# A hybrid attention and convolution layer on one core: weight splits and loads at the start of the convolution stage, and a prompt copy, moved to other places in the program

## The chip, the cores and the metric

The kernel runs on one core of a Trainium2 chip. The metric is the time of one execution on the device in microseconds. The engines are named TensorE (PE), VectorE (DVE), ScalarE (ACT), GpSimd (POOL) and SyncE (SP, which here only issues DMAs).

## The reference, cut to what matters

One layer takes 2048 latent tokens ("sample") with a cache of 128 context tokens, and 128 tokens of a prompt that share the weights.

```python
h = _rms(x, norm_w) * (1 + scale) + shift
z = h @ w_in                       # 1024 -> 8 x 512
q, k, v, g_att, cb, cc, ch, g_conv = jnp.split(z, idx, axis=-1)
q = _rms(q, q_norm_w); k = _rms(k, k_norm_w)          # and rotary for the sample
# differential attention: 4 heads, two maps of 64 each
a = softmax(q0 k0) - lam * softmax(q1 k1);  att = a @ v
att = _rms(att, subln_w) * (1.0 - lam_init) * silu(g_att)
conv = cb * _short_conv(cc * ch, conv_w, conv_b) * silu(g_conv)
y = x + gate * (concat([att, conv]) @ w_out)
```

Everything is float32. The kernel makes each large product in three passes over a high and a low half of both operands (high by high, high by low, low by high).

## The kernel before, in words

The program is written engine by engine; every dependence is a semaphore, and each engine does its instructions in the order of its text. The stages are: modulation and the normalised input `hT`; the values `v`; queries and keys (four heads of ten *units*: five column groups `tg` for the key, five for the query, 448 columns each and 384 in the last); the convolution stage (four slices `f`, five groups `tg`, five *products* `s` in each, for the attention gate, the convolution gate, cb, cc and ch); attention (64 *steps*, in which four pieces `p` of scores are made, with the transposes and the value products of earlier steps between them); and the output product. The prompt's own small attention lies between the first attention steps.

A product takes 24 matmuls of one *weight chunk* (128 output columns) and writes one of five PSUM banks in turn. The 32 chunks come in one stream. SP loads chunk c into one of two buffers `raw` (`load_w`), ScalarE copies it to the high half of a slot of `w`, which also rounds it, and counts `w_hi`; VectorE subtracts that from `raw` for the low half and counts `w_lo` (both in functions `w_split`). TensorE waits for `w_lo` ahead of a chunk's first use; `load_w` waits for it before a buffer is used again. `w` has five slots. Keys use slot 4, queries slot 0; `CV_SLOT` and `CV_RAW` deal slots and buffers to the five products of the convolution.

In the query and key stage VectorE does for each unit a reciprocal, a multiply that frees the bank (`z_used`), and a shuffle; GpSimd does two products with the rotary tables (the first counts `p_t1`), their sum (`zr_ready`) and the subtraction for the low half (`q_lo`); ScalarE does a square, a root and the high half (`q_hi`, two units behind); SP stores both halves (`q_stored`) one unit after the other, in its one queue with the loads. In this stage the last head is the last round of a loop (`Fori`) on ScalarE, VectorE, GpSimd and TensorE; on SP it is written out.

In the prompt's attention TensorE transposes behind step 2 (`prompt_transposes`, counts `pr_mm`), ScalarE copies the result to `atp` (`prompt_hi`, counts `pr_a`), TensorE multiplies it by the values behind step 3 (`prompt_product`), ScalarE copies that to `pro` (`prompt_out`), and step 4 on TensorE starts when that is done, as it uses the same bank.

Of the kernel before, what the change touches and what calls it, by code (L numbers as in the profile page):

```python
# [37 lines left out]
H = 4  # L38
# [15 lines left out]
QK_UNITS = 2 * NG  # L54
# [25 lines left out]
def hymba_layer(nc, a):  # L80
# [8 lines left out]
    with ctx:  # L89
# [243 lines left out]
        ALL = CV0 + H * CV_UNITS  # L333
        CHUNKS = 32
        QKC, CVC = 4, 12
        CV_SLOT = [4, 1, 2, 3, 0]
        CV_RAW = [0, 1, 0, 1, 0]

        def f32(ap):
# [16 lines left out]
        def _(sp):  # L356
            def load_w(c, buf):
                sp.dma_start(raw[:, buf], a["w_in"][c]).then_inc(s_raw[buf], 16)  # L358
# [77 lines left out]
            for h in range(H):  # L436
                for u in range(QK_UNITS):
                    c0, n = GROUPS[u % NG]
                    if u == 2:
                        sp.wait_ge(w_lo, 6 + 2 * h)  # L440
                        load_w(7 + 2 * h, 1)
                    if u == 7:
                        sp.wait_ge(w_lo, 7 + 2 * h)
                        load_w(8 + 2 * h, 0)
                    sp.wait_ge(q_hi, QK_UNITS * h + u + 1)
                    if u == NG - 1:

                        sp.dma_start(a["new_k"][h], qt1[u % 2][:, SPLIT:n]).then_inc(aux_stored, 16)
                    sp.wait_ge(q_lo, QK_UNITS * h + u + 1)
                    dst = spill["k"] if u < NG else spill["q"]  # L450
                    for hl, src in ((0, qhi), (1, qlo)):
                        sp.dma_start(dst[h, hl, :, c0:c0 + n], src[u % 2][:, 0:n]).then_inc(q_stored[u % 2], 16)
# [48 lines left out]
            for f in range(H):  # L501
                c = CVC + CV * f
                for tg in range(NG):
                    c0, n = GROUPS[tg]
                    if tg == 0:
                        sp.wait_ge(w_lo, c + 2)
                        load_w(c + 3, 1)
                        sp.wait_ge(w_lo, c + 3)
                        load_w(c + 4, 0)
                        if f + 1 < H:  # L510
                            sp.wait_ge(w_lo, c + 5)
                            load_w(c + 5, 0)
                            load_w(c + 6, 1)
                    sp.wait_ge(z_used, CV0 + CV_UNITS * f + CV * tg + 1)
                    sp.dma_start(spill["ga"][f, :, c0:c0 + n], gs[:, 0:n]).then_inc(aux_stored, 16)
                    if tg == TG and f + 1 < H:
                        sp.wait_ge(w_lo, c + 6)
                        load_w(c + 7, 0)
                    if not (f == H - 1 and tg == TG):
                        store_conv(f, tg)  # L520
                    if f == H - 1 and tg < TG:

                        if tg == 0:
                            sp.wait_ge(stored, 32 + 32 * NG * f)
                            for i in range(2):
                                sp.wait_ge(v_stored[i], 16 * ((TILES + 1 - i) // 2))
                                sp.wait_ge(q_stored[i], 32 * H * QK_UNITS // 2)
                        sp.wait_ge(z_mm, CV0 + CV_UNITS * f + CV * (tg + 1))
                        first_keys(c0, c0 + n, c0, s_k0 if tg < TG - 1 else s_k)
                        if tg > 0:  # L530
                            load_q(tg - 1, 0, (tg - 1) * P)
                        if tg == 1:
                            sp.wait_ge(w_lo, CHUNKS)
                            load_prompt()
# [458 lines left out]
        def _(act):  # L993
# [110 lines left out]

            for u in range(QK_UNITS):
                qk_unit(0, u, root=u > 0, hi=u > 1)
            with act.Fori(1, H) as h:
                for u in range(QK_UNITS):
                    qk_unit(h, u)
            w_split(CVC + 1, 1, CV_SLOT[1], 6)  # L1110
            qk_unit(H, 0, sq=False)
            qk_unit(H, 1, sq=False, root=False)

            act.wait_ge(q_lo, H * QK_UNITS)

            def conv(f, last):
                for s in range(2, CV):
                    act.wait_ge(z_mm, CV0 + CV_UNITS * f - 4 + s)
                    w_split(0, CV_RAW[s], CV_SLOT[s], {2: 7 + 3 * f, 3: 7 + 2 * f, 4: 8 + 3 * f}[s])
                for tg in range(NG):  # L1120
# [70 lines left out]
            def step(it, t, sc=True, tr=True, tr_last=True, out=True, scale=True, after=False):  # L1191
                n = 4 * it + t
                b = t % 2
                for p in range(4):
# [31 lines left out]
                    if after and p == 0:  # L1226
                        for h in range(H):
                            square(0, h)
                if sc:
                    act.wait_ge(gm_done, n + 1)  # L1230
                    for m in range(2):
# [27 lines left out]
            for it in range(4):  # L1259
                for t in range(4):  # L1260
# [2 lines left out]
                    if n == 1:  # L1263
                        prompt_exp()
                    if n == 3:
                        prompt_hi()
                        prompt_out()
                    if n == 4:
                        act.wait_ge(aux_stored, 16 * (1 + H + H * NG + 1))
# [23 lines left out]
        def _(dve):  # L1293
# [109 lines left out]

            for u in range(QK_UNITS):
                qk_unit(0, u)
            with dve.Fori(1, H) as h:
                for u in range(QK_UNITS):
                    qk_unit(h, u)
            w_split(CVC + 1, 1, CV_SLOT[1])


            dve.wait_ge(q_lo, H * QK_UNITS)
# [45 lines left out]
            def conv(f, last):  # L1458

                dve.wait_ge(cvc, 4 + 6 * NG * f)  # L1460
                dve.tensor_copy(cw[:, 0:4], taps[:, bass.ds(4 * f, 4)]).then_inc(tapped, 1)
                for s in range(2, CV):
                    w_split(CVC + CV * f + s, CV_RAW[s], CV_SLOT[s])
                for tg in range(NG):
                    c0, n = GROUPS[tg]
# [297 lines left out]
```

## Time and profile before

| | us |
|---|---|
| median of three runs | 1779.68 |
| lowest, highest | 1773.22, 1779.86 |
| the profiled execution | 1778.94 |
| its span (first to last instruction) | 1776.8 |
| TensorE busy in the span | 1684.2 (95%) |
| VectorE, ScalarE, GpSimd busy | 1049.4, 787.1, 763.1 |

Times in rows and text are microseconds from the start of the span. A share of busy time is a mean over stages with different limits; what a wait costs is read at its place in the timeline. The profile's mean granted clock of TensorE is 0.983 of its full 2.4 GHz; the lower level is 1.2 GHz, 0.50 in the tables.

### The profile page before, as it was taken

Reading aid. Unit: us, or ns where it says so; the run is one execution under the profiler, and the core shown is the slowest. Engines: PE = TensorE matmul, PEld = TensorE weight load, DVE = VectorE, ACT = ScalarE, POOL = GpSimd, SP = SyncE. Lnnn points to the kernel's source line nnn. Section 1 sums busy time; section 2 is a strip of 40 time slices with the busy share of each in tenths; the row PEclk is TensorE's granted clock in tenths of the full one; section 3 lists DMA queues with packets and bytes.
Section 4 is the critical chain, followed back from the end, with each engine's and each line's share of the span. In section 5 each row is a group of like instructions: output and inputs, shape, how many; then the busy total and the mean of one; then the engine's idle time right before and its main releaser. Section 6 shows DMA issues by size and latency. Waiting matters only on the chain.

```text
span 1776.8 us, 25281 instructions
## 1 busy us (share of the span) xinstructions
PE 1684.2 (95%) x8526; PEld 1461.3 (82%) x8526; DVE 1049.4 (59%) x1397; ACT 787.1 (44%) x1655; POOL 763.1 (43%) x807
## 2 busy tenths in 40 slices
PE   3899999989999999999879999999999999999999
PEld 1688888879999999999757788888888888788889
DVE  2552888863242342322468987777777777665553
ACT  3562333331010010100268888888888888711110
POOL 0000888870000000000178998888888888800000
PEclk7899999999999999999989999999999999999999
DMA  9962223231020020013322222114101101254441
GB/s 357 282 215 97 93 98 105 93 127 57 32 88 31 30 89 28 30 63 99 109 62 88 69 69 71 33 30 86 54 30 35 58 30 44 74 198 166 166 153 46
DMA packets 132626, 163.69 MB, mean 92 GB/s; under 512 B 10592, under 2 KB 121184, under 8 KB 131680
## 3 DMA queue, kind: packets, MB, share of 16 engines
q1 hardware_dynamic: 127440, 158.61, 27.7%
q10 hardware_dynamic: 5136, 4.46, 0.7%
q8 instruction: 27, 0.44, 0.1%
q14 instruction: 23, 0.19, 0.0%
HBM read 112.95 MB, written 50.07 MB: 92 GB/s over the span
## 4 chain that ended last, share of the span: by engine, by line
PE 79%; DVE 9%; issue 4%; DMA 3%; ACT 2%; SPq 2%; POOL 1%; ACTq 1%; DVEq 0%; POOLq 0%
PE ps L721 41%; PE ps L875 11%; PE ps L968 11%; PE ps L864 10%; PE ps L856 4%; DVE stt L1579 4%; DVE e L1561 3%; PE ps L785 2%; DMA scr<-in_xtok 1%; DMA scr<-in_xT 1%; ACT e L1214 1%; PE ps L948 1%; DVE stt L1612 1%; SPq L371 0%; SPq L358 0%
## 5 line engine op out<-in xcount | busy, mean ns | idle before, releaser
L721 PE MATMUL ps<-hT,w 128*128 128x448 f32 (+1 forms) x3360 | 691.5, 365 | 7.5 <-DVE w L1318 7.5
L721 PEld LDWEIGHTS ps<-hT,w 128*128 128x128 f32 x3360 | 623.3, 188 | 69.1 <-issue 19.8
L1579 DVE TENSOR_REDUCE stt<-ps 128x1 f32<-128x1024 f32 x256 | 312.4, 1220 | 127.9 <-PE ps L875 125.7
L875 PE MATMUL ps<-kb,qb 128*128 (+1 forms) x1280 | 333.8, 391 | 31.9 <-ACT e L1214 23.8
L1214 ACT ACTIVATE e<-ps,stt 128x1024 f32<-128x1024 f32 x256 | 285.5, 1115 | 127.1 <-DVE stt L1579 125.4
L864 PE MATMUL ps<-at,vb 128*128 128x256 f32 x1088 | 272.2, 381 | 3.7 <-ACT atto L1171 3.7
L875 PEld LDWEIGHTS ps<-kb,qb 128*128 128x128 f32 x1280 | 205.3, 192 | 71.0 <-issue 21.3
L677 POOL TENSOR_TENSOR stt<-stt,lamc 128x2 f32<-128x2 f32 x64 | 12.5, 195 | 568.2 <-DVE stt L1604 568.2
L864 PEld LDWEIGHTS ps<-at,vb 128*128 128x128 f32 x1088 | 204.0, 190 | 41.8 <-issue 3.8
L683 POOL TENSOR_TENSOR e<-e,stt 128x512 f32<-128x512 f32 (+1 forms) x192 | 211.0, 1099 | 5.0
L1125 ACT ACTIVATE scr<-ps 128x448 f32<-128x448 f32 (+1 forms) x40 | 20.9, 532 | 356.7 <-PE ps L721 356.6
L686 POOL TENSOR_TENSOR e<-e,stt 128x512 f32<-128x512 f32 (+1 forms) x192 | 178.0, 927 | 0.0
L692 POOL TENSOR_TENSOR e<-e 128x512 f32<-128x512 f32 (+1 forms) x128 | 178.0, 1411 | 0.0
L856 PE MATMUL ps<-cst,e 128*128 128x128 f32 x1088 | 166.6, 274 | 0.9 <-ACT at L1163 0.7
L856 PEld LDWEIGHTS ps<-cst,e 128*128 128x128 f32 x1088 | 136.4, 142 | 30.7 <-issue 1.1
L1389 DVE RECIPROCAL qx<-qx 128x448 f32<-128x448 f32 (+1 forms) x40 | 114.8, 2870 | 54.3 <-ACT qx L1090 54.2
L646 POOL TENSOR_TENSOR qx<-qx,scr 128x448 f32<-128x448 f32 (+1 forms) x40 | 45.8, 1145 | 203.5 <-DVE qx L1393 201.4
L1163 ACT ACTIVATE at<-ps 128x512 f32<-128x512 f32 (+1 forms) x256 | 124.1, 512 | 14.2 <-PE ps L856 13.9
L721 PE MATMUL ps<-w,hT 128*128 128x512 f32 x408 | 100.0, 404 | 16.9 <-DVE hT L1365 16.9
L1561 DVE SCALAR_TENSOR_TENSOR e<-e,stt 128x1024 f32<-128x1024 f32 x64 | 109.5, 1711 | 3.9 <-ACT e L1188 3.9
L721 PEld LDWEIGHTS ps<-w,hT 128*128 128x128 f32 x408 | 78.7, 195 | 35.3 <-DVE hT L1365 17.2
L968 PE MATMUL ps<-mixa,wo 128*128 128x448 f32 (+1 forms) x480 | 103.9, 366 | 3.3 <-DVE mixa L1646 3.3
(123 smaller groups left out, 1589.1 us busy)
## 6 DMA issues: line engine op xcount, KB each, us to landing
raw<-in_w_in SPq DMA_DIRECT2D x32, 512.0 KB, 4.0
qb<-spill_q SPq DMA_DIRECT2D x256, 64.0 KB, 2.3
scr<-in_xtok SPq DMA_DIRECT2D x8, 1024.0 KB, 8.1
wad<-in_w_ada SPq DMA_DIRECT2D x4, 2048.0 KB, 17.1
scr<-in_xT SPq DMA_DIRECT2D x8, 1024.0 KB, 6.3
spill_k<-scr SPq DMA_DIRECT2D x32, 224.0 KB, 2.2
spill_q<-scr SPq DMA_DIRECT2D x32, 224.0 KB, 2.2
mixc<-spill_cv SPq DMA_DIRECT2D x8, 896.0 KB, 9.0
```

What stands on the lines that cost most here:

```text
L683: pool.tensor_tensor(e1[:, b, k0:k1], e1[:, b, k0:k1], stt[:, b, 7, 3 + c:4 + c].to_broadcast([P, k1 - k0]), ALU.mult)\
L686: pool.tensor_tensor(e0[:, t, k0:k1], e0[:, t, k0:k1], stt[:, b, 7, c:c + 1].to_broadcast([P, k1 - k0]), ALU.mult)\
L692: add = pool.tensor_tensor(e0[:, t, k0:k1], e0[:, t, k0:k1], e1[:, b, k0:k1], ALU.add)
L721: mm = pe.matmul(out, slot_of(l, j), rhs_of(r, j), start=(i == 0 and j == 0), stop=(i == 2 and j == DJ - 1))
L856: mm = pe.transpose(trbank(g)[:, i * P:(i + 1) * P], e0[:, t, (j0 + i) * P:(j0 + i + 1) * P], ident)
L864: mm = pe.matmul(ps[:, 7, b * 2 * P:(b + 1) * 2 * P], vb[:, js[i]], at[:, b, js[i], :], start=(half == 0 and i == 0), stop=(half == 1 and ...
L875: mm = pe.matmul(out[:, c0 - k0:c1 - k0], qb[:, t, ver, m], keys, start=(ver == 0), stop=(ver == 1))
L968: mm = pe.matmul(ps[:, k % 4, 0:n], wo[:, o, l, j + H * (1 - half)], part[:, r, j, 0:n], start=(half == 0 and i == 0 and j == 0), stop=(ha ...
L1163: act.activation(at[:, t // 2, j0:j0 + cnt, (t % 2) * P:(t % 2 + 1) * P], trbank(g).rearrange("p (j q) -> p j q", j=cnt), ACT.Copy).then_i ...
L1214: act.activation(dst[:, c * 1024:(c + 1) * 1024], ps[:, 2 * c:2 * c + 2, :].rearrange("p c n -> p (c n)"), ACT.Exp, bias=stt[:, b, 0, 3 * ...
L1561: dve.scalar_tensor_tensor(e0[:, t, k0:k1], e0[:, t, k0:k1], stt[:, t % 2, 7, 0:1], e1[:, t % 2, k0:k1], ALU.mult, ALU.add).then_inc(a_rea ...
L1579: dve.tensor_reduce(stt[:, b, 0, 3 * m + c:3 * m + c + 1], ps[:, 2 * c:2 * c + 2, :].rearrange("p c n -> p (c n)"), AX.X, ALU.max, negate= ...
```

## The change

Four parts, in the last head of the query and key stage, the first slice of the convolution stage, and step 3 of attention.

* `CV_SLOT` deals other slots: the third, fourth and fifth product use slots 0, 2 and 3 (before: 2, 3 and 0).
* ScalarE and VectorE leave the loop a round earlier and have the last head written out. The split of chunk 13 (`CVC + 1`) stands behind unit 7 instead of behind unit 9 and the loop; that of chunk 14 behind unit 8 on VectorE, and on ScalarE behind all units' first parts; those of 15 and 16 ahead of the convolution's first group: VectorE has them in front of its wait for the last stores, with a wait of their own for the last unit's first GpSimd product and shuffle. Before, 14 to 16 were all split inside the convolution's first slice, behind that wait.
* SP issues the load of chunk 14 at u=5 instead of u=7, and those of 15 and 16 at u=6 and u=7 instead of behind the last head's stores.
* `prompt_hi` on ScalarE stands in step 3 behind the copy of p=2, instead of behind step 3.

```diff
-        CV_SLOT = [4, 1, 2, 3, 0]
+        CV_SLOT = [4, 1, 0, 2, 3]
...
-                    if u == 7:
+                    if u == (7 if h < H - 1 else 5):
                         sp.wait_ge(w_lo, 7 + 2 * h)
                         load_w(8 + 2 * h, 0)
+                    if h == H - 1 and u == 6:
+                        sp.wait_ge(w_lo, CVC + 2)
+                        load_w(CVC + 3, 1)
+                    if h == H - 1 and u == 7:
+                        sp.wait_ge(w_lo, CVC + 3)
+                        load_w(CVC + 4, 0)
...
# ScalarE
-            with act.Fori(1, H) as h:
+            with act.Fori(1, H - 1) as h:
                 for u in range(QK_UNITS):
                     qk_unit(h, u)
-            w_split(CVC + 1, 1, CV_SLOT[1], 6)
+            for u in range(QK_UNITS):
+                qk_unit(H - 1, u)
+                if u == 7:
+                    w_split(CVC + 1, 1, CV_SLOT[1], 6)
+            act.wait_ge(z_mm, CV0)
+            w_split(CVC + 2, CV_RAW[2], CV_SLOT[2], 7)
             qk_unit(H, 0, sq=False)
+            act.wait_ge(z_used, CV0)
+            w_split(CVC + 3, CV_RAW[3], CV_SLOT[3], 7)
             qk_unit(H, 1, sq=False, root=False)
...
-                for s in range(2, CV):
+                for s in range(CV - 1 if isinstance(f, int) and f == 0 else 2, CV):
...
+                    if p == 2 and isinstance(n, int) and n == 3:
+                        prompt_hi()
...
                     if n == 3:
-                        prompt_hi()
                         prompt_out()
# VectorE
-            w_split(CVC + 1, 1, CV_SLOT[1])
+            for u in range(QK_UNITS):
+                qk_unit(H - 1, u)
+                if u == 7:
+                    w_split(CVC + 1, 1, CV_SLOT[1])
+                if u == 8:
+                    w_split(CVC + 2, CV_RAW[2], CV_SLOT[2])
+            dve.wait_ge(p_t1, 1 + H * QK_UNITS)
+            dve.wait_ge(sh_ready, H * QK_UNITS)
+            w_split(CVC + 3, CV_RAW[3], CV_SLOT[3])
+            w_split(CVC + 4, CV_RAW[4], CV_SLOT[4])
...
-                for s in range(2, CV):
+                for s in [] if isinstance(f, int) and f == 0 else range(2, CV):
```

VectorE at the end of the query and key stage, before, from the multiply of unit 9 to the convolution's first product (rows with `w<-raw,w` are splits, `REGISTER_ALU` and the branch are the loop's):

```order
L1393 SCALAR_TENSOR_TENSOR qx<-ps,qks,qx 128x384 [waits sh_ready,p_t1]
L1396 REGISTER_ALU [waits zr_ready]
L1397 COPY tick<-eps 128x1 [waits z_used]
L1398 STREAM_SHUFFLE qx<-qx 128x384
L1406 REGISTER_ALU
L1406 COMPARE_AND_BRANCH
L1318 TENSOR_TENSOR w<-raw,w 128x1024 [waits w_hi]
L1416 MEMSET scr 128x1 [waits q_stored1,q_stored0,q_lo]
L1416 MEMSET scr 128x1 x3
L1461 COPY cw<-small 128x4 [waits cvc]
L1318 TENSOR_TENSOR w<-raw,w 128x1024 [waits w_hi] x3
L1470 TENSOR_TENSOR scr<-ps,scr 128x448 [waits aux_stored,sig_ready]
```

The same engine in the changed kernel, from the split of chunk 13 behind unit 7 on, over unit 8 and unit 9 (reciprocal, multiply, a tiny copy and shuffle each):

```order
L1333 TENSOR_TENSOR w<-raw,w 128x1024 [waits w_hi]
L1404 RECIPROCAL qx<-qx 128x448 [waits std_ready]
L1408 SCALAR_TENSOR_TENSOR qx<-ps,qks,qx 128x448 [waits sh_ready,p_t1,rstd_ready]
L1412 COPY tick<-eps 128x1 [waits z_used,zr_ready]
L1413 STREAM_SHUFFLE qx<-qx 128x448
L1333 TENSOR_TENSOR w<-raw,w 128x1024 [waits w_hi]
L1404 RECIPROCAL qx<-qx 128x384 [waits std_ready]
L1408 SCALAR_TENSOR_TENSOR qx<-ps,qks,qx 128x384 [waits sh_ready,p_t1,rstd_ready]
L1412 COPY tick<-eps 128x1 [waits z_used,zr_ready]
L1413 STREAM_SHUFFLE qx<-qx 128x384
L1333 TENSOR_TENSOR w<-raw,w 128x1024 [waits w_hi,sh_ready,p_t1]
L1333 TENSOR_TENSOR w<-raw,w 128x1024 [waits w_hi]
```

The splits of chunks 13 and 14 now stand between units 7, 8 and 9, and those of 15 and 16 right behind unit 9, ahead of the memsets that wait for the stores (`q_stored`); before, one stood behind unit 9 and three behind that wait.

ScalarE at the same place, before (`w<-raw` is the high half of a chunk, `qx<-ps,eps` the root of unit 9, `scr<-qx` the high half of units 8 and 9; the last row is the first sigmoid of the convolution):

```order
L1001 ACTIVATE w<-raw 128x1024 [waits s_raw1]
L1090 ACTIVATE qx<-ps,eps 128x384 [waits z_used,sum_mm]
L1103 ACTIVATE scr<-qx 128x448 [waits q_stored0,zr_ready]
L1103 ACTIVATE scr<-qx 128x384 [waits q_stored1,zr_ready]
L1001 ACTIVATE w<-raw 128x1024 [waits s_raw0,z_mm,q_lo]
L1001 ACTIVATE w<-raw 128x1024 [waits s_raw1,z_mm]
L1001 ACTIVATE w<-raw 128x1024 [waits s_raw0,z_mm]
L1125 ACT_TABLE_LOAD [waits z_used]
L1125 ACTIVATE scr<-ps 128x448 [waits z_mm]
```

And in the changed kernel, from the high half of unit 7 on (the copy of chunk 13 stands further up, behind the high half of unit 5):

```order
L1110 ACTIVATE scr<-qx 128x448 [waits q_stored1,zr_ready]
L1008 ACTIVATE w<-raw 128x1024 [waits s_raw0,z_mm]
L1097 ACTIVATE qx<-ps,eps 128x384 [waits z_used,sum_mm]
L1110 ACTIVATE scr<-qx 128x448 [waits q_stored0,zr_ready]
L1008 ACTIVATE w<-raw 128x1024 [waits s_raw1,z_used]
L1110 ACTIVATE scr<-qx 128x384 [waits q_stored1,zr_ready]
L1008 ACTIVATE w<-raw 128x1024 [waits s_raw0,z_mm,q_lo]
L1139 ACT_TABLE_LOAD [waits z_used]
L1139 ACTIVATE scr<-ps 128x448 [waits z_mm]
```

The copies of chunks 14 and 15 now stand between the last high halves; that of chunk 16 alone keeps the wait for all low halves (`q_lo`).

ScalarE in attention step 3, before, from the exponential of piece p=2 on (`e1` and `e0` are rows of exponentials, `at` the copied transposes):

```order
L1214 ACTIVATE e1,stt<-ps,stt 128x1024 [waits a_ready,mx_done]
L1163 ACTIVATE at<-ps 128x4x128 [waits t_mm]
L1203 ACTIVATE e0,stt<-ps,stt 128x128 [waits a1_ready,mxc_done]
L1203 ACTIVATE e1,stt<-ps,stt 128x128
L1214 ACTIVATE e1,stt<-ps,stt 128x1024 [waits mx_done]
L1232 ACTIVATE stt<-stt 128x3 [waits gm_done]
L1232 ACTIVATE stt<-stt 128x3
L1144 ACTIVATE atp<-ps 128x512 [waits pr_mm]
L1148 ACTIVATE pro<-ps 128x512 [waits pr_mm]
```

And in the changed kernel:

```order
L1228 ACTIVATE e1,stt<-ps,stt 128x1024 [waits a_ready,mx_done]
L1177 ACTIVATE at<-ps 128x4x128 [waits t_mm]
L1158 ACTIVATE atp<-ps 128x512 [waits pr_mm]
L1217 ACTIVATE e0,stt<-ps,stt 128x128 [waits a1_ready,mxc_done]
L1217 ACTIVATE e1,stt<-ps,stt 128x128
L1228 ACTIVATE e1,stt<-ps,stt 128x1024 [waits mx_done]
L1248 ACTIVATE stt<-stt 128x3 [waits gm_done]
L1248 ACTIVATE stt<-stt 128x3
L1162 ACTIVATE pro<-ps 128x512 [waits pr_mm]
```

The copy to `atp` has passed the two exponentials of the context (`128x128`), that of piece p=3 and the two small ones.

## Rows read from the trace of the kernel before

**Rows 1.** Waits of TensorE: for whom; us in total, times, longest

```profile
PE ps L721 <- DVE w L1318: 7.5, 2, 5.2
```

**Rows 2.** Timeline of TensorE, convolution's start: start, length, what, [idle before, releaser]

```profile
379.93 5.42 PE L721 MATMUL ps<-hT,w 128*128 128x448 f32 x24
390.57 7.31 PE L721 MATMUL ps<-hT,w 128*128 128x448 f32 x24 [5.23 <-DVE w L1318]
400.15 468.65 PE L721 MATMUL ps<-hT,w 128*128 128x448 f32 x2352 [2.26 <-DVE w L1318]
```

**Rows 3.** Windows there: busy by engine (instructions), then PEclk, DMA share, GB/s

```profile
395.00:396.00 1.00, 1.00 (x6) 0.91 (x5) 0.00 (x0) 0.51 (x1) 0.46 (x1) 0.86 0.60 220
...
401.00:402.00 1.00, 1.00 (x7) 0.93 (x6) 0.35 (x1) 0.61 (x1) 0.00 (x0) 1.00 0.89 332
```

**Rows 4.** Timeline of ScalarE, same place

```profile
383.26 0.58 ACT L1103 ACTIVATE scr<-qx 128x448 fp32r<-128x448 f32 x1 [2.94 <-POOL qx L651]
...
395.49 1.06 ACT L1001 ACTIVATE w<-raw 128x1024 fp32r<-128x1024 f32 x1 [1.53 <-POOL scr L657]
...
419.90 0.55 ACT L1125 ACTIVATE scr<-ps 128x448 f32<-128x448 f32 x1 [13.39 <-PE ps L721]
424.77 0.54 ACT L1125 ACTIVATE scr<-ps 128x448 f32<-128x448 f32 x1 [4.32 <-PE ps L721]
```

**Rows 5.** Timeline of VectorE, same place

```profile
374.21 1.63 DVE L1318 TENSOR_TENSOR w<-raw,w 128x1024 fp32r<-128x1024 f32 x1
...
380.35 2.95 DVE L1389 RECIPROCAL qx<-qx 128x448 f32<-128x448 f32 x1
383.50 0.68 DVE L1393 SCALAR_TENSOR_TENSOR qx<-ps,qks,qx 128x448 f32<-128x448 f32 x1 [0.19 <-DVE qx L1389]
...
385.29 2.55 DVE L1389 RECIPROCAL qx<-qx 128x384 f32<-128x384 f32 x1 [0.32 <-ACT qx L1090]
...
398.46 0.15 DVE L1416 MEMSET scr<- 128x1 f32 x4 [8.02 <-DMA spill_q<-scr]
```

**Rows 6.** Timeline of GpSimd, same place

```profile
374.73 2.14 POOL L648 TENSOR_TENSOR qx<-qx,scr 128x448 f32<-128x448 f32 x1
...
380.76 1.16 POOL L648 TENSOR_TENSOR qx<-qx,scr 128x448 f32<-128x448 f32 x1
...
389.27 2.03 POOL L646 TENSOR_TENSOR qx<-qx,scr 128x384 f32<-128x384 f32 x1 [0.17 <-POOL scr L657]
...
393.36 2.10 POOL L657 TENSOR_TENSOR scr<-qx,scr 128x448 fp32r<-128x448 f32 x2
```

**Rows 7.** SP's timeline, and the DMA view from 300 to 425 (size, us to landing)

```profile
385.25 0.46 SPq L358 DMA_DIRECT2D raw<-in_w_in  x1
...
raw<-in_w_in SPq DMA_DIRECT2D x8, 512.0 KB, 3.9
```

**Rows 8.** Timeline of TensorE behind attention step 3

```profile
916.31 2.07 PE L838 MATMUL ps<-atp,vp 128*128 128x128 f32 x8 [4.43 <-ACT atp L1144]
919.07 2.07 PE L875 MATMUL ps<-kb,qb 128*128 128x512 f32 x4 [0.69 <-ACT pro L1148]
```

**Rows 9.** Timeline of ScalarE, same place

```profile
912.15 0.60 ACT L1163 ACTIVATE at<-ps 128x512 f32<-128x512 f32 x1
912.62 0.38 ACT L1203 ACTIVATE e<-ps,stt 128x128 f32<-128x128 f32 x1
...
914.20 1.11 ACT L1214 ACTIVATE e<-ps,stt 128x1024 f32<-128x1024 f32 x1 [0.75 <-DVE stt L1579]
...
915.68 0.58 ACT L1144 ACTIVATE atp<-ps 128x512 f32<-128x512 f32 x1
```

**Rows 10.** Window in step 4, columns as in Rows 3

```profile
924.00:925.00 1.00, 1.00 (x8) 0.82 (x7) 1.00 (x1) 0.30 (x1) 0.92 (x2) 0.83 0.00 0
```

**Rows 11.** Timeline of VectorE in step 4

```profile
921.18 1.23 DVE L1579 TENSOR_REDUCE stt<-ps 128x1 f32<-128x1024 f32 x1 [6.75 <-PE ps L875]
```

**Rows 12.** Waits of TensorE from 925 us to the end

```profile
PE ps L875 <- ACT e L1214: 15.5, 29, 0.6
```

More of the change, by code:

```diff
@@ L505, in _ @@
                     if tg == 0:
[L506 to L509, printed above, removed]
+                        if f > 0:
+                            sp.wait_ge(w_lo, c + 2)
+                            load_w(c + 3, 1)
+                            sp.wait_ge(w_lo, c + 3)
+                            load_w(c + 4, 0)
                         if f + 1 < H:
@@ L1405, in _ @@
                 qk_unit(0, u)
-            with dve.Fori(1, H) as h:
+            with dve.Fori(1, H - 1) as h:
                 for u in range(QK_UNITS):
                     qk_unit(h, u)
-            w_split(CVC + 1, 1, CV_SLOT[1])
+            for u in range(QK_UNITS):
[8 more added lines that the diff above has]
+            w_split(CVC + 4, CV_RAW[4], CV_SLOT[4])
             dve.wait_ge(q_lo, H * QK_UNITS)
```

## The prediction

> **What bounds the kernel now.** The waits of TensorE come first, since in the convolution stage it is the engine that never rests: from 400.15 us on 2352 matmuls follow one another for 468.65 us without a wait [rows 2], so that nothing there can absorb a gain or give more. Its list of waits has 7.5 us, in two waits, for a weight chunk that VectorE splits [rows 1]; the other place of the change, the prompt copy, comes further down. The timeline of TensorE shows where the two stand. Unit s=0 of the first convolution group starts at 379.93, s=1 stands 5.23 us and starts at 390.57, s=2 stands 2.26 us and starts at 400.15 [rows 2]. The long pause also cost clock: TensorE was granted 1.2 GHz behind it until about 395.3 (the mean of that microsecond is 0.86 of 2.4 GHz), which is why s=1 took 7.31 us [rows 2, 3]. Two units that follow one another without a wait are 4.87 us apart (ScalarE's sigmoids start right behind them, at 419.90 and 424.77 [rows 4]). So without any wait s=1 to s=4 would start at 384.80, 389.67, 394.54 and 399.41. Against 400.15 for s=2 that is a ceiling of 10.48 us, the lost clock included.
>
> **The convolution entry.** I number the ten query and key units of the last head 0 to 9, and the weight chunks by their place in the stream: 13 to 16 serve s=1 to s=4. Each is loaded, copied by ScalarE (high half, 1.06 us [rows 4]) and subtracted by VectorE (low half).
>
> Chunk 13 has lain in its buffer for long. Its split only moves: from behind unit 9 to behind unit 7, whose last instruction ends where the next reciprocal starts, 380.35 [rows 5]. A split beside GpSimd takes 1.63 us in its row (some 1.2 us alone), so it is done at 382.0, 2.8 us before 384.80.
>
> Chunk 14 is the one whose load counts. SP issued it at 385.25, behind the stores, and a load lands in 3.9 us [rows 7]. Now SP asks at u=5 for the split of chunk 12, done at 375.84 [rows 5]; it lands near 380. ScalarE copies it behind the high half of unit 7 (383.26 before [rows 4]). That comes 0.98 us later, for the price of contention: the GpSimd product beside a split took 2.14 us, a free one 1.16 us [rows 6]. So the copy ends at 383.26 + 0.58 + 0.98 + 1.06 = 385.9. VectorE's unit 8 is shifted by 1.63 us and ends at 386.6; the low half then takes until 388.2, 1.4 us before 389.67.
>
> Chunk 15 is loaded when 13 is split (382.0, landing near 386). Unit 9 on VectorE starts at 388.2; its reciprocal takes 2.55 us [rows 5], its multiply some 0.8 us more with the gap, so 391.6. GpSimd's first product of unit 9, for which the new wait asks, then runs 391.65 to 392.7, and ScalarE copies chunk 15 meanwhile. Low half: 392.7 to 394.3. Needed 394.54: just in time.
>
> Chunk 16 is held by the old wait for all low halves of the queries (`q_lo`). GpSimd ended them at 393.36 + 2.10 = 395.46, from a unit 9 begun at 389.27 [rows 6]; it now begins at 391.65, so 397.85. Copy and subtraction (1.06 and some 1.2 us) end at 400.2, 0.8 us after 399.41. This is what is late next. Behind it VectorE waits for the last stores (8.02 us before [rows 5]); they land near 401 and the first result of the convolution is due when its bank is needed again, at 405, so nothing more is lost.
>
> The entry thus gives 10.5 - 0.8 = 9.7 us. Bounds: no contention, no wait left, 10.5 us; the GpSimd chain three products (some 3 us) later than I have it, 6.7 us. I take 9.7, since the contention is in rows for just this pairing. The Trainium skill ("SBUF — State Buffer", section "Who interferes with whom") says more than the row: VectorE and GpSimd take a shared port pair as an exclusive lock, and the loser stands for the whole of the other's instruction. By that each of three splits would hold GpSimd for all of its 1.2 us instead of 0.98, an estimate of 0.7 us more on the last wait, and a sum of 1765.9 us; the trace agrees with a lock in kind, and its 0.98 us is used.
>
> The slots only change places: slot 0 is free when the last query unit has been multiplied, before s=0 starts at 379.93, and the copy into it comes at 384.8. The unrolled last head adds rows for ScalarE and VectorE and no work; ScalarE has idle time to cover it (2.94 us before one instruction [rows 4]), and TensorE runs without waits through this stretch. On SP the three loads pass stores of units 5 to 9. At u=6 SP stands until 382.0 and at u=7 until 388.2, while the stores behind these waits wait for GpSimd's low halves of units 6 and 7 anyway. The first of these ends 2.14 us and two products of 1.16 us behind 380.76 [rows 6], with a gap near 385.3; the second just before unit 9 begins, 391.5: cover of 3.3 us each.
>
> **The prompt copy.** After step 3 TensorE has nothing until 916.31: it waits 4.43 us for `atp`, multiplies at 1.2 GHz for 2.07 us, waits 0.69 us for `pro`, and starts step 4 at 919.07 [rows 8]. ScalarE had copied `atp` only at 915.68, behind two softmax activations for the context, an exponential and two small ones [rows 9], though the transposes that it copies stand ahead of step 3 on TensorE. In its new place, behind the copy at 912.15, it runs from about 912.7 to 913.3. The context exponentials move from 912.62 to 913.2, ending near 914.0, and the exponential behind them started at 914.20 because VectorE's maximum ended then [rows 9]: the cost is nothing. TensorE multiplies from 913.3 to 914.4; `pro` runs where `atp` ran, 915.7 to 916.3, and step 4 starts at 916.3. That is 2.7 us.
>
> What returns of the clock is open. It came back at about 924.3 (924 to 925 shows 0.83 [rows 10]), so step 4 ran 5.2 us at half clock and at most 2.6 us of it can return. Two pauses of 1.4 and 2.0 us now stand in place of 4.43. A pause of 5.23 us took the clock; one of 2.26 us did not (1.00 from 401 to 402), with 7 us of work ahead of it [rows 2, 3]. Both ends stay in the range; I take half, 1.3 us.
>
> **The sum.** 9.7 + 2.7 + 1.3 = 13.7 us off the profiled execution's 1778.94 us: 1765.2. That execution lies 0.74 us under the median of the three runs (1779.68), so I say 1765.5. A measurement of this kernel tells about 0.5% (8.9 us) from no change, so faster means under 1770.8.
>
> **The rivals.** (a) The forecast, 10.5 to 15.7 us gained (1763 to 1768): 0.62. (b) The wait re-forms: the chain VectorE, GpSimd, `q_lo`, chunk 16 comes out some 3 to 4 us longer, so that s=3 and s=4 stand for 3 to 4 us together, and the clock does not return at the prompt: 6 + 2.7 = 8.7 us, 1770.2. For it speaks that chunk 15 has 0.2 us in hand and that both engines are full there; against it, that every duration is a row of the same pairing. 0.20, a third of it below 1770.8 by more than the runs vary. (c) The loads do not pass: the load of chunk 14 is held as before by stores, or its split by the ScalarE queue, so that only the first wait goes (5.23 us plus the 2.4 us of clock in s=1), and the prompt's gain is lost to VectorE, which is late with its maxima in steps 4 and 5: 7.6 us or less, 1771 to 1779. Against: 375.84 is a time in the trace. 0.11. (d) Slower. While TensorE stands at the prompt, the other engines catch up: VectorE had 6.75 us of rest there [rows 11]. If step 4 begins with their backlog, TensorE's scores wait once more in every step for the exponential that frees their bank; from 925 us on they did so 29 times for 15.5 us, 0.53 us each [rows 12]. With 60 steps left that is up to 32 us: 1778.9 - 13.7 + 32 = 1797. It decides from 26 such waits, where it has eaten the whole gain. Against it: of the 6.75 us some 2 us are still left in the new order. 0.07.
>
> **How the numbers follow.** Faster by over 0.5%: 0.62 + 0.07 of (b) + 0.03 of (c) = 0.72. Within: 0.13 + 0.08 + 0.02 = 0.23. Slower: 0.05. The range reaches from the full ceiling with the spread of the runs (the fastest of three lay 6.5 us under the median), 1759, to the upper part of (b) and the start of (c), 1773.
>
> **What would show it.** Right: the waits for split weights fall from 7.5 to about 1 us, with one left ahead of s=4; the convolution's s=2 starts near 389.7 and keeps full clock; the load of chunk 14 is issued near 376; `atp` runs near 912.7 on the old clock of events (some 9.7 us earlier in the new trace), and the wait for it is 1.4 us, that for `pro` 2 us. Wrong: a wait of 2 us or more ahead of s=3 or s=4, a clock of 1.2 GHz there, SP standing past the low half of unit 7, or more than 40 waits of the scores for the exponential.

## The result, and the profile after

| | before | after |
|---|---|---|
| median (lowest to highest), us | 1777.37 (1773.22 to 1782.08) | 1768.77 (1763.58 to 1772.72) |
| ratio to before, 95% interval | | 0.9947 (0.9934 to 0.9960) |
| span of the profiled execution | 1776.8 | 1767.0 |

The change makes the kernel faster by 0.53% (0.40 to 0.66%), some 9.4 us (7.1 to 11.7). That is clear of no change; whether it is over the 0.5% that I named as measurable, the interval does not settle. (The two medians of the table alone give 0.9952, which lies in it.) The forecast was 13.7 us. The median lies in the range, and the sum was some 4 us too large. I read the trace of the changed kernel in the order of the sum.

**The entry.** TensorE's waits, those of the two places (line, releaser: us in total, times, longest). There is no longer a row for `w` at all; [rows 1] had 7.5 us in two waits. The first row belongs to rival (d).

```profile
PE ps L882 <- ACT e L1228: 22.1, 34, 2.7
...
PE ps L882 <- ACT pro L1162: 1.9, 1, 1.9
PE ps L845 <- ACT atp L1158: 1.4, 1, 1.4
```

The timeline of TensorE (start, us, instructions, idle time before and its releaser). From s=0 at 380.56 the matmuls run on past the end of this view; with its end set to 390.7 it has the 48 of s=0 and s=1 (second row), and the first matmul of s=2 starts at 390.78. Here [rows 2] had two pauses. The last two rows are the prompt's product and the first of step 4, which answer to [rows 8].

```profile
380.56 50.68 PE L728 MATMUL ps<-hT,w 128*128 128x448 f32 x243
...
380.56 10.38 PE L728 MATMUL ps<-hT,w 128*128 128x448 f32 x48
...
907.47 1.16 PE L845 MATMUL ps<-atp,vp 128*128 128x128 f32 x8 [1.42 <-ACT atp L1158]
910.50 2.07 PE L882 MATMUL ps<-kb,qb 128*128 128x512 f32 x4 [1.87 <-ACT pro L1162]
```

The windows of the two places (length, busy time and instructions of each engine, granted clock, DMA). The entry keeps the whole clock, which [rows 3] had only just got back at 395 to 396 (0.86); at the prompt it is 0.50 from 910 on.

```profile
380.00:390.00 10.00, 10.00 (x48) 8.79 (x48) 9.85 (x11) 2.69 (x5) 9.48 (x7) 1.00 0.51 172
390.00:400.00 10.00, 10.00 (x50) 9.09 (x49) 5.05 (x7) 4.39 (x5) 7.41 (x7) 1.00 0.43 158
400.00:410.00 10.00, 10.00 (x51) 9.07 (x49) 6.57 (x17) 1.10 (x3) 0.00 (x0) 1.00 0.37 128
909.00:910.00 1.00, 0.00 (x0) 0.00 (x0) 0.00 (x0) 1.00 (x5) 1.00 (x2) 0.68 0.00 0
910.00:916.00 6.00, 5.50 (x16) 4.33 (x17) 2.84 (x6) 2.30 (x5) 1.41 (x4) 0.50 0.16 45
916.00:917.00 1.00, 1.00 (x10) 1.00 (x9) 0.60 (x1) 0.36 (x1) 1.00 (x2) 0.91 0.00 0
```

The timeline of VectorE has the four splits (chunks 13 to 16) and the wait for the last stores behind them.

```profile
380.65 1.56 DVE L1333 TENSOR_TENSOR w<-raw,w 128x1024 fp32r<-128x1024 f32 x1
...
386.54 1.57 DVE L1333 TENSOR_TENSOR w<-raw,w 128x1024 fp32r<-128x1024 f32 x1
...
392.74 2.02 DVE L1333 TENSOR_TENSOR w<-raw,w 128x1024 fp32r<-128x1024 f32 x1 [0.73 <-POOL qx L653]
398.85 1.23 DVE L1333 TENSOR_TENSOR w<-raw,w 128x1024 fp32r<-128x1024 f32 x1 [4.08 <-ACT w L1008]
400.57 0.15 DVE L1440 MEMSET scr<- 128x1 f32 x4 [0.50 <-DMA spill_q<-scr]
```

They end at 382.21, 388.11, 394.76 and 400.08; the working had 382.0, 388.2, 394.3 and 400.2. As s=0 itself starts at 380.56 and not at 379.93, each is 0.2 to 0.75 us earlier than in the working when counted from s=0. The wait for the stores, 8.02 us in [rows 5], is 0.50 us.

The timelines of SP (loads of chunks 14 to 16), of GpSimd (a product beside a split, and the unit-9 pair that ends `q_lo`) and of ScalarE (the copy of chunk 16, then the first two sigmoids that follow one another) show the chain:

```profile
376.36 0.33 SPq L358 DMA_DIRECT2D raw<-in_w_in  x1
...
382.24 0.33 SPq L358 DMA_DIRECT2D raw<-in_w_in  x1
...
388.14 0.33 SPq L358 DMA_DIRECT2D raw<-in_w_in  x1
```

```profile
381.08 2.13 POOL L655 TENSOR_TENSOR qx<-qx,scr 128x448 f32<-128x448 f32 x1
...
395.61 2.11 POOL L664 TENSOR_TENSOR scr<-qx,scr 128x448 fp32r<-128x448 f32 x2
```

```profile
397.76 1.06 ACT L1008 ACTIVATE w<-raw 128x1024 fp32r<-128x1024 f32 x1 [1.55 <-POOL scr L664]
...
410.82 0.55 ACT L1139 ACTIVATE scr<-ps 128x448 f32<-128x448 f32 x1 [9.71 <-PE ps L728]
415.78 0.55 ACT L1139 ACTIVATE scr<-ps 128x448 f32<-128x448 f32 x1 [4.41 <-PE ps L728]
...
906.80 0.61 ACT L1158 ACTIVATE atp<-ps 128x512 f32<-128x512 f32 x1
```

The load of chunk 14 goes out at 376.36 (376 forecast), chunk 16 is copied when GpSimd has ended `q_lo` at 397.72 (397.85 forecast), and its split ends at 400.08, 0.6 us before TensorE comes to s=4 (400.70). One row is not as in the working: the two sigmoids are 4.96 us apart. The same pair was 4.87 us apart before [rows 4]. TensorE stands nowhere here and has the whole clock, yet a product takes some 0.09 us longer.

**Where the 9.8 us between the two spans lie.** I cut both executions at the same places.

| stretch, us | before | after | gain |
|---|---|---|---|
| start to s=0 of the first slice | 379.93 | 380.56 | -0.63 |
| s=0 to s=2 | 20.22 | 10.22 | 10.00 |
| s=2 to the first scores | 469.36 | 470.96 | -1.60 |
| first scores to the end of step 3 on TensorE | 42.37 | 44.32 | -1.95 |
| end of step 3 to the start of step 4 | 7.19 | 4.44 | 2.75 |
| start of step 4 to the end | 857.73 | 856.50 | 1.23 |

The third row is the pace: in the first slice 18 products of 448 columns from s=2 on at some 0.09 us each make the 1.60 us. The fourth is clock: before, windows of 1 us show less than the whole clock, mostly 0.50, from 873 to 877 and from 897 to 901; after, from 865 to 872, 882 to 886 and 895 to 900. In the ten kernels profiled here, which are alike in these steps but for the place of one copy in step 3, that stretch took 42.0 to 45.9 us. The last row is mostly clock, too: behind step 4 it fell twice before (0.83 from 1540 to 1550, 0.79 from 1578 to 1586) and once after (0.79 from 1566 to 1574). One fall is worth some 1.7 us (an estimate: 0.17 of 10 us).

### The profile page after: what moved, and what is told of

The parts are those of the page before. It is cut to its first block, busy times and chain, and to the rows that moved or that the text cites. A ratio compares the mean times of both kernels' runs of the same rounds, so it can differ in the third digit from the quotient of the medians.

```text
span 1767.0 us, 25234 instructions
## 1 busy us (share of the span) xinstructions
PE 1684.5 (95%) x8526; PEld 1458.9 (83%) x8526; DVE 1050.7 (59%) x1397; ACT 787.3 (45%) x1655; POOL 765.0 (43%) x807
## 4 chain that ended last, share of the span: by engine, by line
PE 82%; DVE 8%; issue 3%; ACT 2%; DMA 2%; SPq 2%; ACTq 1%; DVEq 0%
PE ps L728 43%; PE ps L882 12%; PE ps L975 11%; PE ps L871 10%; PE ps L863 4%; DVE stt L1603 4%; DVE e L1585 3%; PE ps L792 2%; DMA scr<-in_xT 1%; ACT e L1228 1%; PE ps L955 1%; DVE stt L1636 1%; SPq L371 0%; DMA scr<-in_xtok 0%; SPq L358 0%
## 5 line engine op out<-in xcount | busy, mean ns | idle before, releaser
L882 PE MATMUL ps<-kb,qb 128*128 (+1 forms) x1280 | 336.0, 393 | 31.1 <-ACT e L1228 22.1
L975 PE MATMUL ps<-mixc,wo 128*128 128x448 f32 (+1 forms) x480 | 107.0, 372 | 0.0
```

The lines of the kernel that those rows point to most:

```text
L882: mm = pe.matmul(out[:, c0 - k0:c1 - k0], qb[:, t, ver, m], keys, start=(ver == 0), stop=(ver == 1))
L975: mm = pe.matmul(ps[:, k % 4, 0:n], wo[:, o, l, j + H * (1 - half)], part[:, r, j, 0:n], start=(half == 0 and i == 0 and j == 0), stop=(ha ...
```

## The experiments

The pace, the clock at the prompt, and what each part is worth were open. Theory A: how fast products follow one another is set by an earlier pause of TensorE, so the changed kernel loses pace because it no longer pauses. Its rival: something else of the change (the new slots, the other engines' traffic) slows the matmuls.

### The entry alone

```diff
# ScalarE
-                    if p == 2 and isinstance(n, int) and n == 3:
-                        prompt_hi()
...
                     if n == 3:
+                        prompt_hi()
                         prompt_out()
```

> The change without its prompt part: the copy to atp stands behind step 3 again. Theory A (the entry is worth less than its pauses, because TensorE keeps a slower pace when nothing interrupts it: 4.96 instead of 4.87 us for a product of 448 columns, some 18 products, 1.7 us): from the start of the convolution's s=0 to the first scores 481.2 us, against 489.6 in the kernel before, all products of the first slice at 4.96; in time 8.4 us less than before, ratio 0.9953. Theory B (the pace of the changed kernel was an accident of its one profiled execution): products at 4.87, 479.5 us, 10 us less, ratio 0.994. The wait for atp is back at 4 to 4.5 us in both. Steps 0 to 3 take 42.4 us if TensorE's clock falls there as in the kernel before, 44.3 if as in the changed one.

Measured: 1769.96 us, 0.9957 (0.9943 to 0.9972). From s=0 to the first scores it took 481.18 us, to the hundredth as in the changed kernel, and the pause for `atp` is 4.43 us again. The two sigmoids in its timeline of ScalarE are 4.96 us apart:

```profile
409.92 0.55 ACT L1139 ACTIVATE scr<-ps 128x448 f32<-128x448 f32 x1 [9.71 <-PE ps L728]
414.88 0.55 ACT L1139 ACTIVATE scr<-ps 128x448 f32<-128x448 f32 x1 [4.42 <-PE ps L728]
```

So the entry's part of the change is 0.43% (0.28 to 0.57%), some 7.6 us.

### The prompt copy alone

```diff
# ScalarE, in the kernel before
+                    if p == 2 and isinstance(n, int) and n == 3:
+                        prompt_hi()
...
                     if n == 3:
-                        prompt_hi()
                         prompt_out()
```

> The prompt part alone: all of the convolution's entry as before. Both theories: the pauses behind step 3 shrink by 2.7 us. If the clock is not lost there (as half of the prediction had it), step 4 comes back another 1 to 2.6 us, 4 to 5 us less than before, ratio 0.9975; if it falls again, as in the changed kernel (1.2 GHz from 909.7 to 916.1), 2.7 us, ratio 0.9985, which the runs' spread may hide. The two waits for split weights (5.2 and 2.3 us) and the pace of 4.87 us behind them are back.

Measured: 1777.3 us, 0.9989 (0.9975 to 1.0004), not told from no change. End of step 3 to step 4 took 4.44 us, 2.75 less than before, as in the changed kernel. The product of the two ratios, 0.9946, is that of the whole change: the parts add up. This profile has one surprise at the entry, which the edit does not touch (timeline of TensorE, then of ScalarE):

```profile
390.48 6.42 PE L721 MATMUL ps<-hT,w 128*128 128x448 f32 x24 [5.23 <-DVE w L1319]
400.12 31.13 PE L721 MATMUL ps<-hT,w 128*128 128x448 f32 x142 [3.22 <-DVE w L1319]
```

```profile
421.78 0.55 ACT L1125 ACTIVATE scr<-ps 128x448 f32<-128x448 f32 x1 [15.15 <-PE ps L721]
426.74 0.55 ACT L1125 ACTIVATE scr<-ps 128x448 f32<-128x448 f32 x1 [4.42 <-PE ps L721]
```

The clock came back sooner behind the first pause, so s=1 took 6.42 us and not 7.31, and the second pause is as much longer, because the chunk sets its end: 400.12 and 400.15. This pause of 3.22 us took the clock again (0.78 from 399 to 401, 0.58 from 401 to 404), and the products then went at 4.96 us. Behind the 2.26 us of [rows 2] it stayed at 1.00 and they went at 4.87.

### A pause put back ahead of s=1

TensorE waits ahead of s=1 for the split of the next chunk too.

```diff
-                            pe.wait_ge(w_lo, CVC + CV * f + s + 1)
+                            pe.wait_ge(w_lo, CVC + CV * f + s + 1 + (s == 1))
```

> The changed kernel, in which TensorE's s=1 of each convolution slice waits for the split of the next chunk as well (chunk 14 in the first slice, done at 388.1, while s=0 ends near 385.5): a pause of some 2.7 us where the changed kernel has none. Theory A (a pause with the clock kept sets the faster pace until the group of 384 columns): 19 products at 4.87 instead of 4.96 us give 1.8 us back, so s=0 to the first scores takes some 482.2 us, against 481.2 in the changed kernel; if the clock falls, the slow pace stays and it costs 3 to 6 us. Rival (the faster pace came from the old loads or slots): products at 4.96, 484 us.

Measured: 1779.93 us in one run (before on this chip: 1779.91 in the median), 494.14 us from s=0 to the first scores. My number for the whole is missed, since the added wait bites in all four slices. Timeline of TensorE, the first of the four pauses and the second:

```profile
387.73 43.58 PE L728 MATMUL ps<-hT,w 128*128 128x448 f32 x206 [2.34 <-DVE w L1333]
...
509.97 68.31 PE L728 MATMUL ps<-hT,w 128*128 128x448 f32 x328 [2.22 <-DVE w L1333]
```

They come to 9.5 us and each took clock: behind the first it was 0.73 from 387 to 390 and 0.71 from 390 to 393, at the others 0.73 from 513 to 516, 0.81 from 631 to 636 and 0.70 from 755 to 760. The sigmoids of the first slice, which the test was for, are back at the old pace (timeline of ScalarE):

```profile
413.91 0.55 ACT L1139 ACTIVATE scr<-ps 128x448 f32<-128x448 f32 x1 [13.36 <-PE ps L728]
418.78 0.55 ACT L1139 ACTIVATE scr<-ps 128x448 f32<-128x448 f32 x1 [4.32 <-PE ps L728]
```

In the second slice it was 4.86, in the third and fourth 4.96. New slots and splits stand here as in the changed kernel, so the rival falls for the first slice. Yet that slice had the fast pace ahead of its pause already (its s=0 takes 5.32 us, that of [rows 2] 5.42), and a pause did not bring the fast pace every time. Nor does the clock decide it, as I had expected: it fell behind all four.

### A short pause in each slice

At one place in each slice TensorE waits for the bank of the product just done rather than the bank that is due.

```diff
-                        pe.wait_ge(z_used, CV0 + CV_UNITS * f + CV * tg + s - 4)
+                        pe.wait_ge(z_used, CV0 + CV_UNITS * f + CV * tg + s - (0 if (tg, s) == (1, 0) else 4))
```

> The changed kernel, in which TensorE waits at the second group of each convolution slice until VectorE has taken all five products of the first group: a pause of some 0.8 us, four times. Theory A (a pause sets the faster pace until the last group): behind it 15 products of a slice take 4.87 instead of 4.96 us, so each pause of 0.8 us returns 1.4 us: 481.2 to some 478.8 us from s=0 to the first scores. Rival (the faster pace before came from something else in the first slice, loads or the slots, or needs a longer pause): products at 4.96, 3.2 us more, 484.4 us.

Measured: 1762.58 us, 0.9913 (0.9891 to 0.9935). Four pauses of 0.72 us stand in it, and the stretch from s=0 to the first scores is 1.75 us shorter than without them (expected: 2.4). The timeline of TensorE has the first, that of ScalarE the sigmoids behind it:

```profile
405.97 72.22 PE L728 MATMUL ps<-hT,w 128*128 128x448 f32 x355 [0.72 <-DVE scr L1508]
```

```profile
411.14 0.54 ACT L1139 ACTIVATE scr<-ps 128x448 f32<-128x448 f32 x1 [10.60 <-PE ps L728]
416.00 0.55 ACT L1139 ACTIVATE scr<-ps 128x448 f32<-128x448 f32 x1 [4.32 <-PE ps L728]
```

Products follow at 4.86 us until the group of 384 columns, in each of the four slices. Against the changed kernel, counted from s=0, the sigmoids are 0.88 us late behind the first pause, and 0.46 us early at the end of the slice: 1.34 us gained for 0.88. Only the pause was changed here, and the pace changed in all four slices: a pause can set it. The rest of this profile's gain lies elsewhere and is not the pause's: 2.3 us in steps 0 to 3, whose clock differs between all kernels, and 3.3 us behind the start of step 4, where the clock came back after some 3 us and not after 7, and did not fall again (1.00 from 1540 to 1600, where the changed kernel has the fall at 1566 to 1574). The ratio, too, is lower than the changed kernel's by 0.0034, some 6 us; no run shows what brings the 4 us beyond the pause.

### The prompt copy still earlier

`prompt_hi` one piece earlier, and TensorE waits for `pro` only ahead of its first value product in step 4, with scores and transposes in front.

```diff
# TensorE
                         if p == 1 - half:
+                            if isinstance(n, int) and n == S_PV:
+                                pe.wait_ge(pr_a, 3)
...
-                    if n == S_PV:
-                        pe.wait_ge(pr_a, 3)
# ScalarE
-                    if p == 2 and isinstance(n, int) and n == 3:
+                    if p == 1 and isinstance(n, int) and n == 3:
                         prompt_hi()
```

> The changed kernel, with the copy to atp one piece earlier (p=1 of step 3), and with TensorE's wait for pro moved from the start of step 4 to its first value product, ahead of which two pieces of scores and transposes stand. Both pauses (1.4 and 1.9 us) should go. Theory A (the clock falls behind step 3 because of these pauses): it stays, so 3.3 us for the pauses and 1 to 2.8 us for 5.6 us at half clock; 4 to 6 us less than the changed kernel, ratio to before 0.9915. Rival (step 4 is limited by ScalarE's exponentials of step 3, or the clock falls anyway): the wait turns into one for the exponential of p=3, and 0 to 3 us come back, ratio 0.993 to 0.9947.

Measured: 1763.55 us, 0.9917 (0.9895 to 0.9939). Both waits are gone; the timeline of TensorE and the windows show what that does to the clock:

```profile
910.03 1.15 PE L845 MATMUL ps<-atp,vp 128*128 128x128 f32 x8
911.21 1.17 PE L882 MATMUL ps<-kb,qb 128*128 128x512 f32 x4
912.30 0.77 PE L863 MATMUL ps<-cst,e 128*128 128x128 f32 x5
913.77 1.21 PE L882 MATMUL ps<-kb,qb 128*128 128x512 f32 x4 [0.71 <-ACT e L1228]
```

```profile
905.00:910.00 5.00, 4.25 (x24) 3.13 (x24) 3.92 (x8) 4.67 (x10) 4.17 (x6) 1.00 0.01 3
910.00:915.00 5.00, 4.26 (x24) 3.21 (x23) 4.82 (x8) 4.31 (x12) 4.71 (x5) 1.00 0.19 52
```

Step 3 to step 4 is 1.02 us and not 4.44, and from step 4 to the end 1.1 us fewer: 4.5 us. Its span, 1766.6, hides this, because this execution reached s=0 4.02 us later than the changed kernel's (384.58), in code that the edit does not touch. So the pauses of 1.4 and 1.9 us together kept the clock down, and the clock was there to be had. It gave back 1.1 us where half of the 5.7 us at half clock would be 2.8 (an estimate); TensorE now waits for ScalarE in step 4 (0.71 us in the last row of the timeline).

### The loads later in SP's queue

The changed kernel with SP's three loads at u=7, 8 and 9. That of chunk 14 is then where it was before; those of 15 and 16 stand later than in the changed kernel, but not behind all stores as before.

```diff
-                    if u == (7 if h < H - 1 else 5):
+                    if u == 7:
...
-                    if h == H - 1 and u == 6:
+                    if h == H - 1 and u == 8:
...
-                    if h == H - 1 and u == 7:
+                    if h == H - 1 and u == 9:
```

> The changed kernel with its three loads put back in SP's queue: chunk 14 at u=7, as before, 15 at u=8 and 16 at u=9 (13 to 16 are split at the new places). If the loads matter: chunk 14 lands near 390, its split ends near 393, 2.6 us after s=2 could start; 15 near 399 and 16 near 404.5 each come some 1 us late or just in time: TensorE stands 2.5 to 5 us in all, and the waits for VectorE's splits are back in its list. If the places of the splits alone make the gain (rival): no wait, 481.2 us from s=0 to the first scores.

Measured: 1773.93 us in one run, beside 1779.91 before. Three waits are back, 7.7 us, more than I expected (timeline of TensorE; its last row is the start of step 4):

```profile
391.40 5.12 PE L728 MATMUL ps<-hT,w 128*128 128x448 f32 x24 [1.95 <-DVE w L1333]
397.68 5.12 PE L728 MATMUL ps<-hT,w 128*128 128x448 f32 x24 [1.16 <-DVE w L1333]
407.37 23.92 PE L728 MATMUL ps<-hT,w 128*128 128x448 f32 x109 [4.57 <-DVE w L1333]
...
917.69 1.20 PE L882 MATMUL ps<-kb,qb 128*128 128x512 f32 x4 [1.49 <-ACT pro L1162]
```

SP issues the load of chunk 14 at 385.07 and that of chunk 16, between the stores of units 8 and 9, at 400.45. From s=0 to the first scores it is 489.46 us, before 489.58: with new slots and splits but these later loads the entry gains nothing. What this profile gains on that of before lies elsewhere: 3.1 us at the prompt and 3.3 us from step 4 to the end, with the clock kept in step 4. Behind its last pause the pace in the first slice is 4.86, then 4.96, as theory A has it.

### The pieces that gained, together

The early prompt copy with the short pause; and the same with the pause in the loop's slices at their first product.

```diff
# second version, TensorE; the first has the loop as it was, and (1, 0)
-            with pe.Fori(0, H) as f:
+            def conv_slice(f, pause):
...
-                        pe.wait_ge(z_used, CV0 + CV_UNITS * f + CV * tg + s - 4)
+                        pe.wait_ge(z_used, CV0 + CV_UNITS * f + CV * tg + s - (0 if (tg, s) == (pause, 0) else 4))
...
+            conv_slice(0, 1)
+            with pe.Fori(1, H) as f:
+                conv_slice(f, 0)
```

> Both additions to the changed kernel together: the short pause at the second group of each slice, and the earlier prompt copy with the later wait for pro. Theory A: their gains add, as they stand in different stages: 1.75 us (481.2 to 479.4, s=0 to the first scores) and some 4.4 us behind step 3 (4.44 to 1.2 us of pause, and the clock kept in step 4): ratio to before some 0.991, about 1761 us. Rival: the gains measured for each were runs of luck with the clock, and the ratio stays at 0.9947.

Measured: 1760.9 us, 0.9897 (0.9879 to 0.9915), with 480.35 us from s=0 to the first scores. One slice of the four, the third, did not take the fast pace behind its pause (timeline of ScalarE, second slice and third):

```profile
529.80 0.55 ACT L1139 ACTIVATE scr<-ps 128x448 f32<-128x448 f32 x1 [17.13 <-PE ps L728]
534.66 0.55 ACT L1139 ACTIVATE scr<-ps 128x448 f32<-128x448 f32 x1 [4.32 <-PE ps L728]
...
649.43 0.55 ACT L1139 ACTIVATE scr<-ps 128x448 f32<-128x448 f32 x1 [16.59 <-PE ps L728]
654.39 0.55 ACT L1139 ACTIVATE scr<-ps 128x448 f32<-128x448 f32 x1 [4.42 <-PE ps L728]
```

And the first slice had the fast pace from s=0 on, ahead of its pause: its first 120 matmuls take 24.80 us; in the kernel with the short pause alone they take 25.26 us (timelines of TensorE of the two, up to the pause). The edits do not touch this stretch, so a stream can start at either pace without a pause, and some 0.45 us of the gain is not the pause's.

```profile
379.57 24.80 PE L728 MATMUL ps<-hT,w 128*128 128x448 f32 x120
...
380.00 25.26 PE L728 MATMUL ps<-hT,w 128*128 128x448 f32 x120
```

> As the combination, but in slices 1 to 3 the short pause stands ahead of the first group instead of the second, so that 20 products follow it instead of 15 until the group of 384 columns. Theory A: 5 products more in each of three slices at 4.87 instead of 4.96 us: 1.4 us less, 478 us from s=0 to the first scores. Rival (the faster pace needs a longer run or another cause): no change against the combination, or 0.5 us for the pause ahead of the first group being longer.

Measured: 1760.69 us, 0.9895 (0.9877 to 0.9912), with 477.47 us, 3.7 less than the changed kernel and 2.9 less than the first version, where I had expected 1.4; about half of it is the third slice, which has the fast pace here. The first slice again had it from s=0 on. This is the fastest version, 1.05% below before; the two can't be told apart by their times. Against the early copy alone the gain is 0.2%, and those intervals still overlap.

## Why the prediction was right or wrong

**The entry: the mechanism right, the pace mis-sized.** Of 9.7 us 8.4 came (10.00 - 1.60). On the span's clock every step of the chain was met within 0.5 us: the loads past the stores, the copies, the four splits, `q_lo`, VectorE's wait for the stores that eats nothing. SP's standing at u=6 and u=7 cost nothing; it issued the loads within 0.1 us of the splits that free their buffers. The 0.8 us left ahead of s=4 did not appear, for two reasons. Counted from s=0 the last split ended at 19.52 us and not at 20.27: VectorE was faster in the written-out head, where the 0.19 us ahead of each multiply [rows 5] are gone, while the working had it add rows and nothing else. And TensorE came to s=4 at 20.14 us and not at 19.48. The step that failed is "two units that follow one another without a wait are 4.87 us apart": I took the pace from rows that stood behind the very pauses that the change removes. The later slices of before ran at 4.96, and I didn't look there (its timeline of ScalarE, second slice, 4.95 us apart):

```profile
538.59 0.55 ACT L1125 ACTIVATE scr<-ps 128x448 f32<-128x448 f32 x1 [16.30 <-PE ps L721]
543.54 0.55 ACT L1125 ACTIVATE scr<-ps 128x448 f32<-128x448 f32 x1 [4.42 <-PE ps L721]
```

Over the 20 products ahead of the group of 384 columns that is 1.8 us. The first product took another 0.3 us (5.26 us from its start to the next, where the working had 4.87). Together 2.1 us too much, less the 0.8 saved ahead of s=4. Part of this is chance: of the eight kernels with the splits at their new places three began the first slice at the fast pace, and the changed kernel is not among them.

**Contention as in the rows.** GpSimd's product beside a split took 2.13 us, so 0.98 us more than its 1.15 alone, as I had taken it. The splits stretch as well: 1.56 and 1.57 us beside a product, 2.02 where it overlaps two, 1.23 alone. GpSimd's product ended 1.00 us behind the split (383.21 and 382.21), about what it takes alone, so it stood for what was left of the split. The exclusive lock in the Trainium skill ("SBUF — State Buffer", section "Who interferes with whom") agrees with these rows; the full 1.2 us that I had worked out from it for GpSimd is not seen.

**The prompt's pauses right.** 2.75 us for 2.7, in the change and in the copy alone, with the waits of 1.4 and 1.9 us as said.

**The clock in step 4: half of 2.6 taken, nothing came.** Before, step 4 ran 5.2 us at half clock; now from 910.50 until about 916.2, 5.7 us (916 to 917 shows 0.91). I compared each new pause by itself with one of 2.26 us that had kept the clock. Here the clock fell at about 909.4 (909 to 910 shows 0.68), within the second pause, although both are shorter than that one. It is no rule: of the five profiles with these two pauses four lost the clock here, and that of the kernel with the later loads, where it had been low just before (0.57 from 902 to 910), kept it, its second pause 1.49 us long and its step 4 at full pace (1.20 us where the changed kernel has 2.07). With both pauses gone it stayed in all three kernels, and step 4 to the end took 0.5 to 1.1 us less; in the kernel with the later loads 2.1 us less. So the 1.3 us was a fair size for a clock that is kept, and what failed is that it is kept.

**What I had no term for.** The stretch before step 3 ends cost 1.95 us, by where the clock falls there. I hold that for chance, since it varies by 3.9 us between kernels alike in it; no run took it apart. The start (-0.63) is of that kind, and the rest (1.23) goes with one fall of the clock fewer behind step 4. Together they come to -1.35 us, a third of what this execution lacks of the 13.7. The sum: 8.40 + 2.75 - 1.95 - 0.63 + 1.23 = 9.8.

**The rivals.** The wait did not re-form (b): no row of it is left, and the load goes out at 376.36, so (c) falls too. (c)'s mechanism is real, though: with the loads later in the queue the entry gains nothing. (d) did not come: 34 waits for the exponential in all, 22.1 us, where before's list has 37 and 23.8 us.

**Open.** What decides whether a product takes 4.87 or 4.96 us. In all 21 slices with no pause that began at 4.96 us, in six kernels, it stayed. Pauses of 0.72 us gave the fast pace in nine of the ten slices that did not have it ahead of them. Longer ones gave it behind 2.26 us (before), 2.22 us (second slice of the kernel with the pause at s=1) and 4.57 us (the later loads), but not behind 3.22 us (the prompt copy alone) nor in the third and fourth slice of the kernel with the pause at s=1. The granted clock does not tell them apart: it stayed at 1.00 only behind the first of these. And three of the ten kernels began the first slice at the fast pace, with no pause ahead of it.

## What to carry to other kernels

A pace that bounds a ceiling should be read from a stretch that is as the changed kernel will be, here the second to fourth slice, and not from the one behind the wait that is to go. Where splits, copies and loads free one another through a chain of buffers, moving some may gain nothing: with the loads later the other moves were worth nothing here, and the places of the loads decided over 8 us (one run; the loads moved without the splits were not tried). Where a pause is cut to two shorter ones, the clock may stay lost; taking both out gave 4.5 us more than shortening them.

## What the runs showed of the hardware

At the whole granted clock one stream of matmuls (24 of 448 columns to a product, each with its weight load) has two paces, 4.865 and 4.96 us a product, 202.7 and 206.7 ns a matmul. A pause as short as 0.72 us mostly brought the faster, which lasted until the group with 384 columns, some 14 products later, so that waiting for 0.72 us paid. Three of the ten kernels began the stage at it with no pause ahead. Pauses of 2.3 us may cost the clock or not: 2.26 us at 397.9 left it at 1.00, 2.34 us at 385.4 was followed by 0.73 and 0.71.
